# Sliding attention: the next queries projected beside it, the merge gates whole between its pairs

**Profile.** The page is one execution under the profiler, slowest core; times in us unless marked ns, Lnnn a source line. Parts: engine busy times, 40 slices in busy tenths (PEclk is TensorE's granted clock), DMA queues, the critical chain, the costliest instruction groups (busy, mean ns, idle before and its releaser), DMA issues. The chain is left out here.

```text
span 3467.6 us, 43564 instructions
## 1 busy us (share of the span) xinstructions
PE 3260.8 (94%) x17544; PEld 2848.6 (82%) x17544; DVE 1692.0 (49%) x2690; ACT 1219.8 (35%) x1847; POOL 1180.9 (34%) x844
## 2 busy tenths in 40 slices
PE   6999999998998999999998999989899999999997
PEld 6779999988887899999875788777787688888885
DVE  6579998453356799945425044433335321000014
ACT  5552221452265422225414254344423422222222
POOL 3316532115332373311443343211453433333232
PEclk8999999999999999999998999999999899999998
DMA  5111222204310112220231411111342111111111
GB/s 153 31 31 31 69 79 90 50 26 166 105 56 25 37 47 77 87 93 1 91 120 49 153 48 40 43 49 37 114 131 75 47 45 47 49 49 49 43 49 55
DMA packets 292157, 228.50 MB, mean 66 GB/s; under 512 B 37351, under 2 KB 266390, under 8 KB 291574
## 3 DMA queue, kind: packets, MB, share of 16 engines
q1 hardware_dynamic: 264278, 122.38, 13.1%
q0 software_dynamic: 21920, 82.13, 6.4%
q10 hardware_dynamic: 5760, 21.22, 1.5%
HBM read 175.31 MB, written 52.16 MB: 66 GB/s over the span
## 5 line engine op out<-in xcount | busy, mean ns | idle before, releaser
L668 PE MATMUL big<-H,wsp 128*128 128x348 f32 (+3 forms) x9600 | 1903.8, 358 | 61.4 <-POOL H L1784 25.6
L668 PEld LDWEIGHTS big<-H,wsp 128*128 128x128 f32 (+1 forms) x9600 | 1661.6, 190 | 270.6 <-issue 32.9
L1784 POOL TENSOR_TENSOR wsp<-raw,wsp 128x1024 fp32r<-128x1024 f32 (+2 forms) x246 | 541.6, 2202 | 1514.4 <-ACT wsp L1232 1503.5
L668 PE MATMUL big<-SP,wsp 128*128 128x512 f32 x1920 | 451.9, 395 | 0.0
L668 PEld LDWEIGHTS big<-SP,wsp 128*128 128x128 f32 x1920 | 360.2, 188 | 89.8 <-issue 0.7
L1232 ACT ACTIVATE wsp<-raw 128x1024 fp32r<-128x1024 f32 (+2 forms) x246 | 238.4, 969 | 495.5 <-PE big L668 370.4
L2486 DVE MAX8 top<-SC 128x8 f32<-128x528 f32 (+4 forms) x320 | 336.8, 1053 | 0.0
L2490 DVE MATCH_REPLACE8 SC<-top,SC 128x528 f32<-128x528 f32 (+4 forms) x320 | 334.2, 1046 | 0.0
L2645 DVE TENSOR_TENSOR X<-X,big 128x1024 f32<-128x1024 f32 (+1 forms) x26 | 29.6, 1138 | 478.0 <-PE big L668 478.0
L817 PE MATMUL small<-V,PT_a 128*128 128x64 f32 x1152 | 146.2, 272 | 0.1
L817 PEld LDWEIGHTS small<-V,PT_a 128*128 128x128 f32 x1152 | 141.3, 191 | 3.7 <-ACT PT_a L1327 0.4
(11 more groups left out here) (321 smaller groups left out, 3671.7 us busy)
## 6 DMA issues: line engine op xcount, KB each, us to landing
raw<-in_w_in SPq DMA_DIRECT2D x108, 512.0 KB, 3.9
raw<-in_w_ff SPq DMA_DIRECT2D x64, 512.0 KB, 4.0
raw<-in_w_out SPq DMA_DIRECT2D x24, 512.0 KB, 5.3
gate_b_scratch<-tm POOLq DMA_DIRECT2D x16, 522.0 KB, 3.2
gate_a_scratch<-tm ACTq DMA_DIRECT2D x16, 522.0 KB, 2.9
tm<-gate_a_scratch POOLq DMA_DIRECT2D x16, 522.0 KB, 3.8
tm<-gate_b_scratch POOLq DMA_DIRECT2D x16, 522.0 KB, 4.6
tm<-xT_scratch POOLq DMA_DIRECT2D x16, 522.0 KB, 5.3
```

The source lines that it names most:

```text
L668: mm = pe.matmul(dst(o, width), w[wp][:, k, 0:cols], rhs(xp, k)[:, t0:t0 + width], start=(k == 0 and i == 0), stop=(k == rows - 1 and i == 2))
L1784: pool.tensor_tensor(dst, src, hi.bitcast(F32), ALU.subtract).then_inc(*S.inc(name, *key))
```

**Old kernel.**

- Time, median of 3 runs: 3468.1 us (3463.93 to 3471.08)
- The profiled execution: 3469.37 us, span of its trace 3467.6 us
- TensorE (PE) busy: 3260.8 us, 94% of the span
- VectorE (DVE), ScalarE (ACT), GpSimd (POOL) busy: 1692.0, 1219.8, 1180.9 us
- Granted TensorE clock, mean: 0.975
- Sliding attention with its projections: about 2215 to 2488 us of the span
- Costliest group: PE line 668, projections from H: 1903.8 us busy, 61.4 us idle before it

**Task.**

```python
proj = h @ w_in[l] + b_in[l]
qa, ka, va, qb, kb, vb, ga, gb = jnp.split(proj, IN_SPLITS, axis=-1)
...
qb = partial_rotary(qb.reshape(B, S, SWA_Q_HEADS, HEAD_DIM), pos)
kb = partial_rotary(kb.reshape(B, S, SWA_KV_HEADS, HEAD_DIM), pos)
...
y_na = neighbourhood_attention(qa, ka, va, na_rpb[l]) @ w_branch_na[l]
y_swa = windowed_gqa_with_sink(qb, kb, vb, swa_sink[l]) @ w_branch_swa[l]
mixed = jax.nn.sigmoid(ga) * y_na + jax.nn.sigmoid(gb) * y_swa
```

**Change tried.** The queries of pair `c + 1` are projected beside pair `c`, in the place where a raw gate was. Gates 9 to 14 are projected whole between the pairs (one ahead of pairs 0 and 3, two ahead of 1 and 2), their sigmoid is taken at once, and they go out from two buffers of their own (`kept` is doubled). Gate 15 goes beside pair 3 and is the only one with a late sigmoid. Of the eight chunks beside a pair, two stand after the first unit's scores and one after the second's, ahead of the first turned row; the other five after units 3, 5, 7, 9 and 11. The rotation matmul of pairs 1 to 3 now stands after the first chunk of the first gate, and the last block of the pair before is turned back after its third chunk. GpSimd takes the cosine product of pair `c + 1` as soon as its queries are there.

```diff
-M2_FIRST, M2_BEFORE, M2_BESIDE = 9, (9, 11, 13, 15), (10, 12, 14)
+M2_FIRST, M2_BEFORE, M2_BESIDE = 9, ((9,), (10, 11), (12, 13), (14,)), (15,)
...
-        BESIDE_FROM = (1, 2, 4, 5, 7, 8, 10, 11)
+        BESIDE_FROM = (0, 0, 1, 3, 5, 7, 9, 11)
...
+            project_at(("swq", 0), [("raw_copied", "swq", 0)], 1)
+            turn_values("swv", 0, 0)
             for c in range(4):
-                project_at(("swq", c), [("raw_copied", "swq", c)], 0 if c else 1, last if c else None)
-                if c == 0:
-                    turn_values("swv", 0, 0)
-                first = ("m2", M2_BEFORE[c])
-                claim(first, [("m2_sigmoid", M2_BEFORE[c])], 1)
-                part_of(first, range(1))
-                rotate2(("swq", c), 0)
-                part_of(first, range(1, 6))
+                for i, m in enumerate(M2_BEFORE[c]):
+                    job, final = ("m2", m), i == len(M2_BEFORE[c]) - 1
+                    at = 1 if final else 0
+                    claim(job, [("m2_sigmoid", m)], at)
+                    if i == 0:
+                        part_of(job, range(1))
+                        rotate2(("swq", c), 1 - at)
+                        part_of(job, range(1, 3))
+                        if c:
+                            turn_back(last)
+                    part_of(job, range(0 if i else 3, KC))
                 for e in (("q_stacked", "swq", c), ("k_split", "swk", 0)):
                     pe.wait_ge(*S.at(*e))
 
                 def before_swa(k):
-                    if k in (0, 1):
-                        part_of(first, [6 + k])
-                    elif k == 3 and c == 0:
+                    if k == 3 and c == 0:
                         pe.wait_ge(*S.at("v_ready", "swv", 0))
 
-                last = attention([u for u in units_b["s"] if u["c"] == c], before_swa, M2_BESIDE[c] if c < 3 else None)
+                last = attention([u for u in units_b["s"] if u["c"] == c], before_swa,
+                                 ("swq", c + 1) if c < 3 else ("m2", M2_BESIDE[0]))
...
                 split_q2("swq", c, tm[:, 2, :], [("roped", "swq", c)])
-
-                gate_m2(M2_BEFORE[c], (c + 1) % 2, (f"attn_out{(c + 1) % 2}", 3 + c) if c else ("v_ready", "swv", 0))
+                for m in M2_BEFORE[c]:
+                    act.wait_ge(*S.at("projected", ("m2", m)))
+                    if m >= 11:
+                        act.wait_ge(*S.at(f"m2_out{m % 2}", m - 2))
+                    act.activation(kept[:, m % 2, :], ps2(psum_of[("m2", m)]), ACT.Sigmoid,
+                                   bias=b_in2[:, MG2 // P + m:MG2 // P + m + 1]).then_inc(*S.inc("m2_sigmoid", m))
+                    act.wait_ge(*S.at("m2_sigmoid", m))
+                    act.dma_start(gb_d[m - 8][:, 0:SEQ], kept[:, m % 2, :]).then_inc(*S.dma(f"m2_out{m % 2}", m))
+                    after(("m2", m))
...
-                def keep_gate(k):
-
-                    m = M2_BESIDE[c]
+                def keep_beside(k):
+
+                    job = ("swq", c + 1) if c < 3 else ("m2", M2_BESIDE[0])
+                    to, column = (tm[:, 3, :], SWQ0 // P + c + 1) if c < 3 else (kept[:, 1, :], MG2 // P + M2_BESIDE[0])
                     if k in (13, 15):
                         i = k // 15
...
-            for c in range(4):
+            def cosines(c):
                 after(("swq", c))
                 times_cos(("swq", c), tm[:, 2, 0:SEQ], tm[:, 3, 0:SEQ], trig2[:, 0, :],
                           [("raw_copied", "swq", c), ("q_stacked", "swq", c - 1) if c else ("k_split", "swk", 0)])
-                for m in M2_BEFORE[c:c + 1] + M2_BESIDE[c:c + 1]:
+
+            cosines(0)
+            for c in range(4):
+                for m in M2_BEFORE[c]:
                     after(("m2", m))
                 if c < 3:
+                    cosines(c + 1)
```

More of the change, by code:

```diff
@@ L168, in program @@
         rows_b, PT_b, Ob_b, kept = over(x_at, [("rows_b", [P, 4, 5 * P], F32), ("PT_b", [P, 2, 5, P], F32),
-                                          ("Ob_b", [P, 2, 4 * P], F32), ("kept", [P, SEQ], F32)])
+                                          ("Ob_b", [P, 2, 4 * P], F32), ("kept", [P, 2, SEQ], F32)])
         rows_a, PT_a, meta_p, meta_pt, Ob_a, gated_a, meta_v, meta_q, mask0 = over(x_at, [
@@ L307, in program @@
             loads.append((("swq", c), *wsrc(w2, 0, SWQ0 + c * P, P, 8)))
-            for m in M2_BEFORE[c:c + 1] + M2_BESIDE[c:c + 1]:
+            for m in M2_BEFORE[c] + (M2_BESIDE if c == 3 else ()):
                 loads.append((("m2", m), *wsrc(w2, 0, MG2 + m * P, P, 8)))
@@ L405, in earlier_b, with beside_kept @@
             return blocks_b[at] if at >= 0 else None
-        BESIDE_FROM = (1, 2, 4, 5, 7, 8, 10, 11)
+        BESIDE_FROM = (0, 0, 1, 3, 5, 7, 9, 11)
+        def beside_kept(job, half):
+            if job[0] == "m2":
+                return ("gate_kept", job[1], half)
+            return ("raw_copied", *job) if half else ("raw_copied", *job, "first half")
         def opens_b(u):
@@ L752, in attention @@
                     if beside is not None and k in BESIDE_FROM:
-                        mm = products(("m2", beside), hi_lo(H), pieces2, None, [BESIDE_FROM.index(k)],
+                        mm = products(beside, hi_lo(H), pieces2, None, [i for i, at in enumerate(BESIDE_FROM) if at == k],
                                       lambda o, width: big[o // BANK][:, 2 * BANK:3 * BANK])
                         if k == BESIDE_FROM[-1]:
-                            mm.then_inc(*S.inc("projected", ("m2", beside)))
+                            mm.then_inc(*S.inc("projected", beside))
                 free[0] = [("masked", *units[-1]["key"])]
@@ L761, in attention @@
                     for s in range(2):
-                        free[s].append(("gate_kept", beside, s))
+                        free[s].append(beside_kept(beside, s))
                 return units[-1]
@@ L1684, in _ @@
             for c in range(4):
-                biased("swq", c, SWQ0, 3, "raw_copied", [("k_split", "swk", 0)] if c == 0 else [("q_stacked", "swq", c - 1)])
+                if c == 0:
+                    biased("swq", 0, SWQ0, 3, "raw_copied", [("k_split", "swk", 0)])
                 split_q2("swq", c, tm[:, 2, :], [("roped", "swq", c)])
-                gate_m2(M2_BEFORE[c], (c + 1) % 2, (f"attn_out{(c + 1) % 2}", 3 + c) if c else ("v_ready", "swv", 0))
+                for m in M2_BEFORE[c]:
[7 more added lines that the diff above has]
+                    after(("m2", m))
                 def split_branch(k):
@@ L1694, in split_branch, with between @@
                         split_hi("branches_hi", (b,), H[:, 0, b, 0:SEQ], tm[:, 2 + b % 2, 0:SEQ], [(f"attn_in{b % 2}", b)])
-                def keep_gate(k):
-                    m = M2_BESIDE[c]
+                def keep_beside(k):
+                    job = ("swq", c + 1) if c < 3 else ("m2", M2_BESIDE[0])
+                    to, column = (tm[:, 3, :], SWQ0 // P + c + 1) if c < 3 else (kept[:, 1, :], MG2 // P + M2_BESIDE[0])
                     if k in (13, 15):
                         i = k // 15
[L1701 to L1711, removed]
+                        act.wait_ge(*S.at("projected", job))
+                        act.wait_ge(*(S.at("q_stacked", "swq", c) if c < 3 else S.at("m2_out1", 13)))
+                        act.activation(to[:, i * BANK:(i + 1) * BANK], big[i][:, 2 * BANK:3 * BANK], ACT.Identity,
+                                       bias=b_in2[:, column:column + 1]).then_inc(*S.inc(*beside_kept(job, i)))
+                    elif k == 17:
+                        if c == 3:
+                            act.wait_ge(*S.at(*beside_kept(job, 1)))
+                            act.dma_start(gb_d[job[1] - 8][:, 0:SEQ], to).then_inc(*S.dma("m2_out1", job[1]))
+                        after(job)
+                def between(k):
+                    keep_beside(k)
+                    if c == 3:
+                        split_branch(k)
+                act_attention(act, [u for u in units_b["s"] if u["c"] == c], between)
             split_hi("branches_hi", (7,), H[:, 0, 7, 0:SEQ], tm[:, 1, 0:SEQ], [("gated", "s", 3, 1)])
@@ L2053, in _ @@
                          else [("branches_lo", n - 2)])
+            after(("m2", M2_BESIDE[0]))
             def load_gate_b(n):
                 load(f"mix2_in{n % 2}", ("b", n), tm[:, 2 + n % 2, 0:SEQ], gb_d[n][:, 0:SEQ],
-                     [("mixed", 2, n - 2)] if n >= 2 else [("branches_lo", 6 - n), ("m2_out0", 15), ("m2_out1", 13), ("kept_out", 14)])
+                     [("mixed", 2, n - 2)] if n >= 2 else [("branches_lo", 6 - n), ("m2_out0", 14), ("m2_out1", 15)])
             def load_gate_a(n):
@@ L2581, in place_free @@
                 k = c + (4 if kind == "s" else 0)
-                return ([(f"attn_out{k % 2}", k - 2)] if k >= 2 else []) + \
-                    ([(f"m2_out{k % 2}", M2_BEFORE[k - 5])] if k >= 5 else [])
+                return [(f"attn_out{k % 2}", k - 2)] if k >= 2 else []
```

**Effect.** The kernel now needs 1.1% less time.

| | before | after |
|---|---|---|
| Time, median | 3469.13 us (3463.93 to 3471.08, 4 runs) | 3431.2 us (3429.46 to 3433.67, 4 runs) |
| Ratio, 95% interval | | 0.9894 (0.9876 to 0.9911) |
| Span of the profiled execution | 3467.6 us | 3430.3 us |
| Stretch from the first rotation to the first merge projection | 2229.3 to 2488.1: 258.8 us | 2226.7 to 2452.1: 225.4 us |

The kernel is 37.9 us faster by the medians.

A forecast was written before the change was run, and what follows sets the result against it. The prediction took TensorE, 94% busy, to bound the kernel, so that its waits count. Its terms, 12.5 + 8 + 6 = 26.5 us off, gave 3442 us, range 3434 to 3455.

The forecast's parts named there:

- The first turned row waits for exp: Start of the four sliding-attention pairs: ending the gate before the first scores, with three chunks following, takes 12.5 of 14.3 us off.
- The queries are waited for: Ahead of the pairs' first scores: early queries and 7 to 15 chunks behind the rotation take 8 of 8.9 us off.
- Six chunks go beside pair 3: Pair 3: six more chunks, 9 us, stand beside it where PE has idle time; 6 us counted as gained.
- Its row: Profile row the forecast used for pair 3: PE busy 28.25 of 36.00 us, clock 0.86, idle including the 4.3 us wait.
- the clock of 0.86: Pair 3: the clock at which the forecast read PE as busy 28.25 of 36.00 us.
- grow a little: Pair 3: paced otherwise by ScalarE and GpSimd, it grows a little with six more chunks, 6 of 9 us gained.
- matmuls were counted at a fixed duration: Throughout the sum: a chunk, 6 of 30 matmuls that took 7.55 us, was counted as 1.5 us.
- the strongest way to the other side: Branch splits and a later merge weight at pair 3, and two gates' weights between pairs, cost over 26 us: 3475 us.
- set its pace: Pair 3: idle time beyond the 4.3 us already counted is pacing by ScalarE and GpSimd, which split the branches.

**Why the prediction missed.**

The prediction gave 3442 us, 3434 to 3455, as a sum of three gains of 26.5 us in all. The measured time is 3431.2 us against 3469.13, 37.9 us. It is faster as forecast, but lies below the range. The main cause of the gain is the order of TensorE's pieces (a chunk is six matmuls of a projection): when in the kernel before only the last two chunks of each pair's gate were drawn ahead of its first scores and, in pairs 0 to 2, three chunks of the gate beside it put ahead of the first turned row, sliding attention with its projections took 235.5 us in place of 258.8, 23.3 of the change's 33.4 us. Most of the other 10 us come from the gate projected beside pair 3: put back between the pairs, it cost 9.4 us. All the rest of the change was still in place in that run, and made up the last 0.7 us.

- **The first turned row waits for exp (12.5 us forecast).** Right, a little small. The wait was 14.3 us in four pairs and is 0 after. ScalarE still needs 4.7 us from the sigmoid to the turned row; three chunks and the scores of two units cover it. With only one chunk ahead of that row, 11.0 us of wait came back and the stretch was 10.6 us longer.
- **The queries are waited for (8 us forecast).** Right in size: 8.9 us went to 0. The reason given named both the queries projected early and the chunks behind the rotation. Only the second was needed for this: with queries still between the pairs and seven chunks behind the rotation in place of five, the wait was 0.3 us.
- **Six chunks go beside pair 3 (6 of their 9 us forecast as gained).** The size is right: pair 3 went from 37.8 to 36.2 us. Without its exp wait of 4.3 us and with 8.9 us of chunks it would have been 42.4 us, so 6.2 us were gained. But the forecast gave no parts for its 6 us, and that they fit is partly luck. It took the exp wait of 4.3 us out of 7.75 us of idle time, which leaves 3.45 us, and yet counted 6 us. Its row was also read amiss: it begins 5.8 us into the pair and ends 4 us behind it, so it holds only 2.1 us of that wait, which ran from 2453.8 to 2458.1 us. The forecast named the clock of 0.86 there and put no price on it. In the traces the idle time of the pair fell by 6.2 us (10.0 to 3.8 us), 1.9 us more than the exp wait, and the other 4.3 us are shorter matmuls: 27.80 us busy and 8.9 us more would be 36.7 us, and it was 32.36 us, as the clock went from 0.86 to 1.00. The chunks themselves keep it up: with the gate back between the pairs the clock in pair 3 was 0.85. The pair would grow a little apart from the wait, it was argued: it grew by 2.7 us. This is where projecting the queries a pair early pays. With the gate beside pair 3 and the queries between the pairs, TensorE waited 8.3 us for the queries of pair 3, and the stretch took 237.5 us.
- **The step that failed: matmuls were counted at a fixed duration, so the clock stood in the sum at nothing.** Behind some of the waits the granted clock fell, and the next matmuls were longer. Before the change, the wait of 2.94 us for the queries ahead of pair 2, which ended at 2386.99, was followed by this, in stretches of 2 us (PEclk is third from the end), and then TensorE's two chunks:

```profile
2386.00:2388.00 2.00, 1.01 (x5) 0.91 (x6) 1.31 (x2) 0.81 (x1) 0.00 (x0) 1.00 0.00 0
2388.00:2390.00 2.00, 2.00 (x7) 1.62 (x6) 0.25 (x3) 0.00 (x0) 0.00 (x0) 0.54 0.00 0
2390.00:2392.00 2.00, 2.00 (x7) 1.56 (x6) 0.36 (x2) 0.00 (x0) 0.00 (x0) 0.61 0.00 0
2392.00:2394.00 2.00, 1.46 (x7) 0.86 (x5) 0.00 (x0) 1.43 (x2) 0.00 (x0) 1.00 0.00 0
```

```profile
2389.63 3.83 PE L668 MATMUL big<-H,wsp 128*128 128x512 f32 x12
```

  The clock goes from 1.00, 2.4 GHz, towards 0.5, 1.2 GHz, for some 4 us; two chunks took 3.83 us there and take 2.94 us after. The Trainium skill, "TensorE: Matmul & The Clock Gate", section "Part 1: The HAM clock gate", states that the half clock is the default and that activity releases it; this trace agrees, with 0.54 behind the idle time and 1.00 again after matmuls. Over the whole stretch the same matmuls were busy 226.5 us before (clock 0.96) and 217.2 us after (clock 1.00): 9.3 us, 4.3 of them in pair 3. Pairs 0 to 2 show most of the rest: each went from about 39.8 to 32.6 us, 7.2 us, of which the exp wait is 3.3 and the two chunks moved out 2.9; 0.9 us a pair is left, and falls to the clock. Together with the projections between the pairs, 33.4 less 23.2 of waits less 6.2 in pair 3, some 4 us were left out: outside of pair 3 the matmuls were 5 us shorter, and small idle times took back about 1 us.
- **The sum.** Waits 23.2 us in place of 20.5, pair 3 6.2 in place of 6, the clock elsewhere some 4 in place of 0: 33.4 us in the stretch against 26.5. The last 4.5 us of the measured 37.9 lie outside the stretch, where both kernels do the same; two traces of the kernel before differed by 2.5 us at the start of the stretch and by less than 0.1 us in its length. Without these 4.5 us the time would have been inside the range, near its low end, so its falling outside is in part chance.

The loss that the forecast named as the strongest way to the other side, waits of TensorE for branches and weights of over 26 us, did not come: just behind the stretch TensorE waits 0.8 us in all for a weight and a branch, and the two gates in a row ran without a gap, 24.5 us busy in 24.5 us.

What stays open is what sets the length of pair 3. It took 34.4 us with nothing beside it and 36.2 us with eight chunks, and 36.1 us when a wait of 2.35 us for exp came back near its start. That ScalarE and GpSimd, which split the finished branches there (26.9 and 21.0 us busy), set its pace was argued, and no run isolated it.

**What to carry to other kernels.**

Where one engine's chain (here sigmoid, weight copy, table load, exp: 4.7 us) stands ahead of the first row of each round, move independent matmul pieces from the steady part to that place; the order of the pieces alone gave 23 us, with no work less. Idle time removed from TensorE can count for more than its length, where the matmuls around it come back to the full clock: here 24.0 us of idle time brought 9.3 us of busy time with it. Before a piece is moved into a stage with idle time, look at what it covered where it stood: filling pair 3 with a gate was worth 9.4 us when the queries were projected a pair ahead, and cost 2 us when they weren't.

**What the runs showed of the hardware.**

The same wait doesn't always lower the clock. In the kernel after with only one chunk ahead of the first turned row, a wait of 2.87 us stood in pair 0 and in pair 1; the chunk behind it took 1.55 us in the first and 2.76 us in the second. In the kernel before, a wait of 3.33 us in pair 0 was followed by a chunk of 2.45 us, and a wait of 3.35 us in pair 1 by one of 1.54 us. So the clock's cost of a wait can't be read from its length alone. The row of the first of these, and its chunk:

```profile
2265.65 0.66 PE L720 MATMUL big<-ident,rows_b 128*128 128x128 f32 x2 [3.33 <-ACT rows_b L1249]
...
2266.74 2.45 PE L668 MATMUL big<-H,wsp 128*128 128x512 f32 x6
```

Nor does a fall need one long wait. In pair 3 of the kernel before the granted clock was 0.50 from 2458 to 2462 us, behind the exp wait of 4.3 us, and again 0.79 and 0.78 from 2478 to 2486 us, where the idle times just ahead were 1.5 us and shorter. What decides between these cases no run here isolates.

The start of the program varies more than the change's stretch: the point at which sliding attention began moved by 9.3 us over seven traces of kernels that do the same work up to there, while its length repeated to 0.1 us in the two traces of the same kernel.
